# Down projection of an encoder layer: eight block products rewritten as seven, and the first norm finished in bf16 rows

### What does this kernel compute?

```python
def reference(x, ...):
    mix = _token_mixing(x, rel_bias, w_in, w_fourier_out, w_attn_out, w_out)
    h = _layer_norm(DEEPNORM_ALPHA * x + mix, ln1_g, ln1_b)
    ff = square(relu(h @ w_up + b_up)) @ w_down + b_down   # 1024 -> 4096 -> 1024
    return _layer_norm(DEEPNORM_ALPHA * h + ff, ln2_g, ln2_b)
# x: (16, 2048, 1024) float32; token mixing = dilated window attention and a 2-D DFT, gated and merged
```

### What was edited?

Per group of 512 tokens, `hidT` is seen as 2 x 2 blocks (halves of the 4,096 hidden channels, halves of the tokens) and `w_down` as 2 x 2 blocks of 2048 x 512. Seven block products (A, B, D, E, F, G, H in `DOWN`), each of 2 x 16 matmuls, take the place of eight. VectorE builds five block sums of `hidT` per group (`left_sum`), each 128 x 4096 elements, one into `sumh` or `sumr`, one into `sumw` (which lies over `wfc`), three in place. ScalarE, VectorE and GpSimd combine the products into the rows (`first_out`, `second_out`, `spread`, `third_out`, `off_diagonal_out`, `diagonal_out`).

The weight sums are made once, during the merge of the first sequence: the queue of SyncE loads sixteen 1 MB pieces of f32 `w_down`, GpSimd makes five sums of each (`combine_blocks`), ScalarE copies two blocks (`raw_blocks`), and the seven blocks are stored in bf16 in HBM. The eight cast DMAs of `w_down` go. The down weights are then loaded as 28 pieces of 512 KB per group (before: 8 of 1 MB) through eight buffers.

For token tiles 4 to 15 of each sequence VectorE finishes the first norm (two operations of 128 x 1024) into bf16 rows `hb`, and TensorE transposes these with one evacuation by ScalarE. Three of each group's four output norms move into the next group's up product. `wfc` is saved to HBM and loaded again for the second sequence. `wdn_s` and `load_wdn` are renumbered accordingly.

```diff
+NWDN = 8
...
-    wdn_d = din("wdn", [8, 128, 8, 512])
+    wdn_d = din("wdn", [16, 128, 4, 512])
...
+    DOWN = ((0, 0, False, "A"), (2, 1, False, "B"), (4, 2, False, "D"), (0, 6, True, "E"), (2, 5, True, "F"),
+            (4, 3, True, "G"), (0, 4, False, "H"))
...
+            if tt >= 4:
...
+                pe.wait_ge(d_hb.sem, d_hb.at((s, tt)))
+                bk = take(("h", s, tt), (a_h, (s, tt)), b)[:, :].bitcast(BF16)
+                for dc in range(8):
+                    ins = pe.transpose(bk[:, dc * 128:(dc + 1) * 128], hb[:, tt % 2, dc * 128:(dc + 1) * 128], identm)
+                ins.then_inc(h_tr.sem, h_tr.tick((s, tt, 1)))
+                return
...
-        def down(s, tq, half, sub, fc, bk):
-            return pe.matmul(bk[:, :], hidT[:, fc, sub * 128:(sub + 1) * 128],
-                             wdn[s][(8 * tq + 4 * half + fc // 8) % 5][:, fc % 8, :], start=fc == 0, stop=fc == 31)
+        def down(s, tq, p):
+            b0, _, goes_on, reader = DOWN[p]
+            left = (hidT[:, 0:16, 0:256], hidT[:, 16:32, 256:512], sumr if tq == 3 else sumh, hidT[:, 0:16, 0:256],
+                    sumw, hidT[:, 16:32, 0:256], hidT[:, 0:16, 256:512])[p]
+            until = a_e if reader == "A" else d_res
+            bks = [take(("down", s, tq, p, i), (until, (s, tq, reader, i)), b0 + i) for i in range(2)]
+            if p >= 2:
+                pe.wait_ge(d_sum.sem, d_sum.at((s, tq, p)))
+            def run(i, h):
+                n = 28 * tq + 4 * p + h
+                for c in range(4 * h, 4 * h + 4):
+                    if p < 2 and i == 0:
+                        pe.wait_ge(a_sq.sem, a_sq.at((s, tq, 16 * p + c)))
+                    ins = pe.matmul(bks[i][:, :], left[:, c, i * 128:(i + 1) * 128], wdn[s][n % NWDN][:, c % 4, :],
+                                    start=c == 0 and not goes_on, stop=c == 15, skip_group_check=True)
+                if h == 3:
+                    ins.then_inc(down_mm.sem, down_mm.tick((s, tq, p, i)))
+                elif i == 1:
+                    ins.then_inc(down_mm.sem, down_mm.tick((s, n, "chunk")))
+            for k in range(8):
+                i, h = (k // 4, k % 4) if p == 6 else (k % 2, k // 2)
+                n = 28 * tq + 4 * p + h
+                if i == 0:
+                    pe.wait_ge(wdn_in[n % NWDN].sem, wdn_in[n % NWDN].at((s, n)))
+                run(i, h)
+                if k in (3, 7):
+                    yield
         def mlp(s):
             for sub in range(4):
...
             pe.wait_ge(d_y.sem, d_y.at((s, 7, 3, "m")))
             for tq in range(4):
                 up(s, tq)
+                t0 = 4 * tq + 4
                 if tq < 3:
-                    mix(s, 4 * tq + 4, 4)
-                bks = [take(("down", s, tq, 0, sub), (d_res, (s, tq, 0, sub)), sub) for sub in range(4)]
-                for g in range(4):
-                    n = 8 * tq + g
-                    pe.wait_ge(wdn_in[n % 5].sem, wdn_in[n % 5].at((s, n)))
-                    for sub in range(4):
-                        for fc in range(8 * g, 8 * g + 8):
-                            if sub == 0:
-                                pe.wait_ge(a_sq.sem, a_sq.at((s, tq, fc)))
-                            ins = down(s, tq, 0, sub, fc, bks[sub])
-                        if g == 3:
-                            ins.then_inc(down_mm.sem, down_mm.tick((s, tq, 0, sub)))
-                    if g < 3:
-                        ins.then_inc(down_mm.sem, down_mm.tick((s, n, "chunk")))
-                    if tq < 3:
...
-                            mix(s, 4 * tq + 5 + g, 4)
-                        turn_h(s, 4 * tq + 4 + g, 6)
...
-                for sub in range(4):
-                    bk = take(("down", s, tq, 1, sub), (d_res, (s, tq, 1, sub)), 4 + sub)
-                    for fc in range(32):
-                        n = 8 * tq + 4 + fc // 8
-                        if sub == 0 and fc % 8 == 0:
-                            pe.wait_ge(wdn_in[n % 5].sem, wdn_in[n % 5].at((s, n)))
-                        ins = down(s, tq, 1, sub, fc, bk)
-                        if sub == 3 and fc % 8 == 7 and fc < 31:
-                            ins.then_inc(down_mm.sem, down_mm.tick((s, n, "chunk")))
-                    ins.then_inc(down_mm.sem, down_mm.tick((s, tq, 1, sub)))
...
+                    mix(s, t0, 6)
+                for p in range(7):
+                    for h, _ in enumerate(down(s, tq, p)):
+                        if tq == 3 and s + 1 < NSEQ:
+                            if p < 6:
+                                x_tile(s + 1, 2 * p + h, 6 + h)
+                            else:
+                                x_tile(s + 1, 12 + 2 * h, 6)
+                                x_tile(s + 1, 13 + 2 * h, 7)
+                        elif tq < 3 and h == 0 and p == 3:
+                            mix(s, t0 + 3, 6)
+                        elif tq < 3 and h == 1 and p < 2:
+                            mix(s, t0 + 1 + p, 6)
+                        elif tq < 3 and h == 1 and p < 6:
+                            turn_h(s, t0 + p - 2, 6)
...
+        def raw_blocks(c):
+            act.wait_ge(blk_in[c % 2].sem, blk_in[c % 2].at(c))
+            if c >= 2:
+                act.wait_ge(comb_out[c % 2].sem, comb_out[c % 2].at(c - 2))
+            copy(comb[c % 2][:, 5:7, :], blk[c % 2][:, 0:4:3, :], a_raw, c)
...
+        def first_out(s, tq, i):
+            act.wait_ge(a_sq.sem, a_sq.at((s, tq, 31)))
+            act.wait_ge(down_mm.sem, down_mm.at((s, tq, 0, i)))
+            copy(e12[:, i, :], bank[place["down", s, tq, 0, i]][:, :], a_e, (s, tq, "A", i))
...
+        def finish(s, tt):
...
+            if tt >= 6:
+                dve.wait_ge(h_tr.sem, h_tr.at((s, tt - 2, 1)))
+            z, sb = row[s][tt % NROW], st[:, tt % 4]
+            dve.scalar_tensor_tensor(out=z, in0=z, scalar=sb[:, 12:13], in1=g1, op0=ALU.subtract,
+                                     op1=ALU.mult).then_inc(d_hb.sem, d_hb.tick((s, tt, "t")))
+            dve.wait_ge(d_hb.sem, d_hb.at((s, tt, "t")))
+            dve.scalar_tensor_tensor(out=hb[:, tt % 2, :], in0=z, scalar=sb[:, 14:15], in1=b1, op0=ALU.mult,
+                                     op1=ALU.add).then_inc(d_hb.sem, d_hb.tick((s, tt)))
...
-        def residual(s, tq, half, sub):
-            key = (s, tq, half, sub)
-            z = row[s][(4 * tq + sub) % NROW][:, half * 512:(half + 1) * 512]
-            dve.wait_ge(down_mm.sem, down_mm.at(key))
-            dve.wait_ge(p_ah.sem, p_ah.at((s, 4 * tq + sub)))
-            dve.tensor_tensor(out=z, in0=bank[place[("down",) + key]][:, :], in1=z,
-                              op=ALU.add).then_inc(d_res.sem, d_res.tick(key))
+        def left_sum(s, tq, p):
+            q = {(h, t): hidT[:, 16 * h:16 * h + 16, 256 * t:256 * t + 256] for h in range(2) for t in range(2)}
+            out, a, b, op = {2: (sumr if tq == 3 else sumh, q[0, 0], q[1, 1], ALU.add),
+                             4: (sumw, q[0, 1], q[1, 1], ALU.add),
+                             6: (q[0, 1], q[0, 1], q[0, 0], ALU.subtract),
+                             3: (q[0, 0], q[0, 0], q[1, 0], ALU.add),
+                             5: (q[1, 0], q[1, 0], q[1, 1], ALU.subtract)}[p]
+            if p == 2:
+                dve.wait_ge(a_sq.sem, a_sq.at((s, tq, 31)))
+                if tq == 3:
+                    for r in range(2):
+                        dve.wait_ge(out_done[r].sem, out_done[r].at((s, 8 + r)))
...
+            if p == 6:
+                dve.wait_ge(d_sum.sem, d_sum.at((s, tq, 4)))
+            if p == 3:
+                dve.wait_ge(d_sum.sem, d_sum.at((s, tq, 6)))
+                dve.wait_ge(down_mm.sem, down_mm.at((s, tq, 0, 1)))
+            if p == 5:
+                dve.wait_ge(d_sum.sem, d_sum.at((s, tq, 3)))
+            dve.tensor_tensor(out=out, in0=a, in1=b, op=op).then_inc(d_sum.sem, d_sum.tick((s, tq, p)))
+        def quarter(s, tq, t, n, i):
+            return row[s][(4 * tq + 2 * t + i) % NROW][:, n * 512:(n + 1) * 512]
+        def second_out(s, tq, i):
+            dve.wait_ge(down_mm.sem, down_mm.at((s, tq, 1, i)))
+            dve.wait_ge(a_e.sem, a_e.at((s, tq, "A", i)))
+            dve.tensor_tensor(out=e12[:, i, :], in0=bank[place["down", s, tq, 1, i]][:, :], in1=e12[:, i, :],
+                              op=ALU.add).then_inc(d_res.sem, d_res.tick((s, tq, "B", i)))
+        def third_out(s, tq, i):
+            z = quarter(s, tq, 1, 1, i)
+            dve.wait_ge(down_mm.sem, down_mm.at((s, tq, 2, i)))
+            dve.wait_ge(p_e.sem, p_e.at((s, tq, i, 1)))
+            dve.tensor_tensor(out=z, in0=bank[place["down", s, tq, 2, i]][:, :], in1=z,
+                              op=ALU.add).then_inc(d_res.sem, d_res.tick((s, tq, "D", i)))
+        def off_diagonal_out(s, tq, p, i):
+            t = p - 3
+            zo, zd = quarter(s, tq, t, 1 - t, i), quarter(s, tq, t, t, i)
+            bk = bank[place["down", s, tq, p, i]]
```

(194 more changed lines are left out.)

154 lines of the change are left out of this document (100 added, 54 removed).

### What did one profiled run look like?

The page is one execution under the profiler, slowest core; times in us unless marked ns, Lnnn a source line. Parts: engine busy times, 40 slices in busy tenths (PEclk is TensorE's granted clock), DMA queues, the critical chain, the costliest instruction groups (busy, mean ns, idle before and its releaser), DMA issues.

```text
span 2171.3 us, 33158 instructions; the slowest of 8 cores (2159.7 to 2171.3 us)
## 1 busy us (share of the span) xinstructions
PE 2100.8 (97%) x11282; PEld 1028.2 (47%) x11282; DVE 1051.1 (48%) x1825; ACT 725.5 (33%) x1276; POOL 338.1 (16%) x299
## 2 busy tenths in 40 slices
PE   6999999999999999999999999989999999999997
PEld 3455555444444444444445555544444444444443
DVE  1225777534545545454232377754345454554533
ACT  2545654222332222223124465532223213122220
POOL 2000000000124124051210000000003140322402
PEclk9999999999999999999999999999999999999998
DMA  9855335766662553627931022165114427245341
GB/s 136 159 69 79 60 60 142 137 128 91 119 241 78 184 185 113 237 78 232 177 100 20 11 51 45 29 153 149 20 20 155 175 87 259 101 178 182 112 174 74
DMA packets 63781, 260.49 MB, mean 120 GB/s; under 512 B 9626, under 2 KB 9778, under 8 KB 52028
## 3 DMA queue, kind: packets, MB, share of 16 engines
q1 hardware_dynamic: 45268, 197.29, 26.3%
q0 software_dynamic: 18352, 61.09, 18.8%
HBM read 299.98 MB, written 38.28 MB: 156 GB/s over the span
## 4 chain that ended last, share of the span: by engine, by line
PE 88%; DVE 4%; DMA 4%; issue 2%; ACT 1%; POOL 1%; SPq 0%; DVEq 0%; POOLq 0%; ACTq 0%
PE bank L566 19%; PE bank L571 18%; PE bank L355 16%; PE bank L500 10%; PE bank L343 8%; PE bank L522 5%; PE bank L538 5%; PE bank L439 3%; PE bank L415 2%; DMA rbc<-rden_s 1%; DMA wup<-wup_s 1%; PE bank L551 1%; DMA xs<-x 1%; DVE st L1028 1%; PE bank L469 1%
## 5 line engine op out<-in xcount | busy, mean ns | idle before, releaser
L566 PE MATMUL bank<-h1T,wup 128*128 128x512 bf16 x2048 | 447.3, 381 | 10.0 <-DVE h1T L1052 7.3
L571 PE MATMUL bank<-wdn,hidT 128*128 128x512 bf16 x2048 | 448.4, 379 | 0.9 <-ACT xT L647 0.9
L355 PE MATMUL bank<-xT,wqk 128*128 128x512 bf16 x1536 | 355.9, 380 | 0.5
L566 PEld LDWEIGHTS bank<-h1T,wup 128*128 128x128 bf16 x2048 | 200.8, 98 | 255.0 <-issue 16.9
L571 PEld LDWEIGHTS bank<-wdn,hidT 128*128 128x128 bf16 x2048 | 200.0, 98 | 235.7 <-issue 1.1
L1090 DVE TENSOR_SCALAR rr<-bank,pvec 128x512 f32<-128x512 f32 x256 | 191.0, 750 | 234.9 <-PE bank L566 233.8
L802 ACT ACTIVATE hidT<-rr 128x512 bf16<-128x512 f32 x256 | 161.1, 629 | 274.7 <-DVE rr L1090 274.4
L500 PE MATMUL bank<-xT,wg 128*128 128x512 bf16 x1024 | 231.2, 379 | 0.0
L355 PEld LDWEIGHTS bank<-xT,wqk 128*128 128x128 bf16 x1536 | 141.4, 98 | 174.0 <-issue 16.7
L891 DVE TENSOR_TENSOR acc<-bank,acc 65x512 f32<-65x512 f32 (+2 forms) x154 | 128.7, 869 | 129.8 <-PE bank L439 129.1
L730 ACT ACTIVATE PT<-bank 128x448 bf16<-128x448 f32 (+1 forms) x320 | 164.9, 568 | 38.2 <-PE bank L415 30.1
(11 more groups left out here) (96 smaller groups left out, 1692.8 us busy)
## 6 DMA issues: line engine op xcount, KB each, us to landing
wup<-wup_s SPq DMA_DIRECT2D x128, 512.0 KB, 4.9
wdn<-wdn_s SPq DMA_DIRECT2D x64, 1024.0 KB, 6.0
row<-x SPq DMA_DIRECT2D x32, 512.0 KB, 7.3
out<-row SPq DMA_DIRECT2D x32, 512.0 KB, 2.6
wqk<-wqk POOLq DMA_DIRECT2D x24, 512.0 KB, 6.6
xs<-x POOLq DMA_DIRECT2D x32, 256.0 KB, 7.5
wup_s<-wup POOLq DMA_DIRECT2D x8, 1024.0 KB, 17.5
rbc<-rden_s SPq DMA_DIRECT2D x32, 256.0 KB, 5.4
```

The lines of the kernel that those rows point to most:

```text
L355: ins = pe.matmul(bk[:, :], wqk[:, k % 2, which, dc, :], xT[s][:, dc, cs512(tq)], start=dc == 0, stop=dc == 7)
L566: ins = pe.matmul(bk[:, :], wup[:, n % 4, dc, (j % 2) * 128:(j % 2 + 1) * 128], h1T[:, dc, :], start=dc == 0, stop=dc == 7)
L571: return pe.matmul(bk[:, :], hidT[:, fc, sub * 128:(sub + 1) * 128], wdn[s][(8 * tq + 4 * half + fc // 8) % 5][:, fc % 8, :], start=fc == ...
```

### What were the times without the change?

| | |
|---|---|
| median of 3 runs | 2173.63 us (2173.07 to 2275.94) |
| the profiled execution's own time | 2172.89 us |
| its span (the slowest core, core 1) | 2171.3 us |
| busy share of the span: TensorE, its weight loads, VectorE, ScalarE, GpSimd | 97%, 47%, 48%, 33%, 16% |
| chain that ended last: TensorE, VectorE, DMA | 88%, 4%, 4% |
| HBM read and written by the core | 299.98 MB, 38.28 MB |

### What was expected?

TensorE, busy 97% of the span, was taken as the bound: 2173.6 - 65 of removed work + 15 given back = about 2123 us, faster by 2.3%; range 2105 to 2155 us.

### Did it help?

New time over old: 1.0713, so slower.

| | before | after |
|---|---|---|
| median of 10 runs | 2174.99 us | 2329.19 us |
| ratio, 95% interval | | 1.0713 [1.0694, 1.0732] |
| profiled execution, own time / span of its slowest core | 2172.89 / 2171.3 us | 2338.29 / 2336.8 us |
| first gate matmul to first up product, first sequence | 188.4 us | 305.2 us |
| MLP of the first sequence | 510.5 us | 543.2 us |

The stages are read from TensorE's timeline on the slowest core of each run. The profiled execution of the kernel after took 9 us more than its median; the four stages gained 116.8, 32.7, 1.8 and 14.5 us in it.

A forecast was written before the change was run, and what follows sets the result against it.

The forecast's parts named there:

- The first merge: First merge: GpSimd's 80 sums of 512 elements, some 95 us, fit within a stage of about 170 us.
- some stall: First merge: some stall, given no size of its own, one of the items in the 15 us given back.
- the 15 us that it gave back in all: Whole kernel: 15 us added for first fills in eight groups, the sequence seam, a longer tail and some first-merge stall.
- The down phase on the other engines: Each group's down phase: VectorE's 55 to 60 us of work fits beside about 65 us of TensorE; sums have several microseconds.
- the estimate of 2.5: Down phase, VectorE: 2.5 us for each of five 4,096-element sums, estimated from 0.40 us for some 448 bf16 elements.
- The bandwidth of the down pieces: Each group's down phase: 10 MB of down weights in 65 us stays below the rate of 1 MB in 6.0 us.
- TensorE's saving of 65 us: TensorE: 256 fewer down matmuls save 56.1 us, 192 row transposes made like the bf16 ones another 9 us.
- The strongest way to the other side: VectorE's chain outlasts eight down products by some 10 us each, GpSimd the first merge by 20: about 2220 us; slowdown over 2%: 0.05.

### Why was the prediction wrong?

The forecast was 2123 us, 2.3% faster; measured were 2329.19 us, 7.1% slower (ratio 1.0713 [1.0694, 1.0732]). The main cause is the preparation of the weight sums in the first merge: left out alone, with the seven products kept, the kernel took 2218.37 us, 110.8 us less. The second is the order of ScalarE's work in the down phase: with two evacuations moved ahead of two norms, and the weight sums out, 2139.89 us, another 78.5 us.

- **The first merge, the step that failed.** The prediction put GpSimd's 80 sums at some 95 us, inside a stage of about 170 us (188.4 in the trace), and gave "some stall" there a share of the 15 us that it gave back in all. The sums took 106 us (1.357 us each), near the forecast. What was not in the sum is how a piece gets in and out: 19.9 us to load and 18.0 us to store, where the prediction had at hand 6.0 us for a 1 MB transfer of another shape. The stretch from the first gate to the first up product went from 188.4 to 305.2 us. A piece is stored as seven runs of 1 KB per partition, 2 MB apart; stored as one run of 7 KB, the same pieces load in 11.7 and land in 6.9 us, and the stretch takes 240.4 us. Whether the length of the runs or their spacing counts was not tried apart. The DMA engines were busy nearly throughout (a share of 0.98 at 155 GB/s, with the long runs 0.86 at 224 GB/s). The Trainium skill, "DMA: Bandwidth & Descriptors", section "Specifications", puts the smallest transfer for line rate at 512 B; the 1 KB runs lie above that mark and still landed in 18.0 us against 6.9, so by this trace lying above it was not enough. Even with long runs TensorE waited 42.5 us for gate weights, whose loads GpSimd issues behind its sums, and which land slowly beside the pieces (a median of 13.8 us, 8.2 before the change); which of the two counts more was not tried.
- **The down phase on the other engines, second step that failed.** That each sum of `hidT` would be ready in time was right: no product waited for one. Each took 2.29 us, near the estimate of 2.5, but by luck: the row that it named, 0.40 us for 448 elements, gives 3.7 us by length. VectorE's work was added up to 55 to 60 us a group and came to 50 us. But only its amount was added up; the banks' release by ScalarE was not followed. ScalarE's program put the evacuation of a transposed tile behind the norm of a later tile that VectorE finishes late; the PSUM bank of the tile stayed taken, and TensorE stood 9.0 us before the fourth mix and 2.1 us before the third transpose of each of six groups. The down phase lasted 78.0 us instead of the forecast 65 (73.7 before the change). With the order mended it lasts 64.8 us.
- **The bandwidth of the down pieces** held in seven of the eight groups. At the seam between the sequences it did not: the last group's pieces took 20.7 us to land beside the next sequence's loads, and its down product 79.0 us (63.5 before the change). With three of those loads started later, on top of the repairs above, the pieces landed in 15.5 us, the down product took 66.6 us and the kernel 2127.21 us, 12.7 us less. The Trainium skill, "DMA: Bandwidth & Descriptors", section "Issuing engines are not separate DMA queues", says that DMAs of all issuing engines share the 16 DMA engines; this trace agrees, since loads on GpSimd's queue slowed the pieces on SyncE's (20.7 against 15.5 us).
- **TensorE's saving of 65 us** was mostly there: in the trace the down matmuls take 45 us less (403 against 448.4), the transposes 10 us less (22.3 against 32.4). With weight sums out, evacuations early and the loads moved, the kernel took 2127.21 us, 46 us less than the one before beside it (ratio 0.979 [0.977, 0.9809]). That this is near the forecast of 2123 us does not confirm it: the time holds no price for the sums, and it rests on repairs of two waits that the prediction did not see. No kernel that makes the sums ran faster than the one before. The tail is 7 us longer (22.2 against 15.0 us after the last matmul), as two output norms stand ahead of the last product's evacuations on VectorE; that was among the 15 us given back.
- **The strongest way to the other side**, a VectorE chain longer than the down product and a merge outlasted by GpSimd, about 2220 us, with a chance of 0.05 for any slowdown over 2%, named both places, each too small: 20 us for the merge against 117, 10 us in each of eight groups against 13 in each of six, and there the delay came through ScalarE's order, not through VectorE's amount of work.

The three changes were made one on top of the other and gave 110.8, 78.5 and 12.7 us; that these lead from 2329 to 2127 us follows from how they were measured. That the first two causes add up is shown apart: moving the first of the two evacuations alone saved 36.6 us with the weight sums in, and 35.6 to 37.6 us with them out.

### What carries over to other kernels?

A one-time preparation that is to hide in another stage is priced by its whole loop, in transfer, compute and transfer out with its real run lengths, and by whatever else the engine that does it issues: here 106 us of sums, meant to hide, lengthened the stage by 117 us. When a PSUM bank is handed round several uses, follow who releases it through that engine's program order; an evacuation behind a norm that another engine feeds late costs more than the evacuation. Here the removed matmuls showed in the time only with both mended (2139.89 us against 2173.42 us before the change), and without the price of the sums.

### What did the runs show of the hardware?

The first of the two VectorE operations that finish a norm slowed to more than twice its time while GpSimd read f32 rows. VectorE in the kernel after, and GpSimd's operation beside the second one:

```profile
2006.61 1.28 DVE L1142 SCALAR_TENSOR_TENSOR row<-row,st,g 128x1024 f32<-128x1024 f32 x1
...
2036.04 2.67 DVE L1142 SCALAR_TENSOR_TENSOR row<-row,st,g 128x1024 f32<-128x1024 f32 x1
```

```profile
2035.28 2.34 POOL L1388 TENSOR_TENSOR row<-row,c 128x1024 f32<-128x1024 f32 x1
```

That operation's 24 executions took 1.276 to 3.045 us, median 1.977. The Trainium skill, "SBUF — State Buffer", section "SBUF: two separate sides", says that a VectorE operation with two SBUF inputs and a GpSimd operation that reads SBUF exclude each other; the trace agrees, the longer one ending about 1.1 us after GpSimd's end (alone it takes 1.28 us in all). It did not decide the time here: with ScalarE's two evacuations moved ahead it was as slow (2.07 us in the mean, as before the move), and TensorE's waits for ScalarE were gone. It does delay the finishes that ScalarE waited for.

After an idle stretch TensorE's next matmuls were slower: 16 of the fourth mix took 6.09 us after 9.0 us of idle, and 3.62 us without. The clock granted from 2042.4 to 2048.4 us, just after that idle stretch, was 0.58 of full speed, near the lower of its two levels (1.2 of 2.4 GHz); from 2048.4 to 2060 us it was 1.00. A mean granted clock of 0.78 in the first merge went with 85 us of idle in 198.
